# Moving the addition of two cross-block scores from VectorE into TensorE's accumulation, in a gated recurrence of eight heads

**Profiler page.** One profiled execution on the slowest core, in us unless ns is written; L12 is line 12 of the kernel. 1 busy time (PEld: TensorE's weight loads), 2 busy tenths in 40 slices (PEclk: granted clock), 3 DMA queues, 4 the chain that ended last, 5 costly groups with the idle time before them and its releaser, 6 DMA issues. The chain is left out here.

```text
span 1058.9 us, 20362 instructions
## 1 busy us (share of the span) xinstructions
PE 1021.7 (96%) x8176; PEld 964.8 (91%) x8178; DVE 766.7 (72%) x1300; ACT 549.6 (52%) x869; POOL 69.7 (7%) x54
## 2 busy tenths in 40 slices
PE   7999999999899999999999999999998899999997
PEld 5988899997677999999999999999997899999997
DVE  5656676867677667498667878787866559887785
ACT  5544455455555556553555545454674555545441
POOL 4000005000000220000020000000001320000000
PEclk9999999999999999999999999999999999999999
DMA  8544345892111456600464766565531347565641
GB/s 278 160 132 144 123 127 168 225 291 82 40 41 54 146 173 187 199 1 1 138 182 121 206 190 182 175 198 160 146 119 40 93 127 210 170 200 172 198 144 40
DMA packets 184141, 153.08 MB, mean 145 GB/s; under 512 B 12477, under 2 KB 176900, under 8 KB 184068
## 3 DMA queue, kind: packets, MB, share of 16 engines
q1 hardware_dynamic: 183858, 152.01, 47.8%
q10 hardware_dynamic: 210, 0.05, 0.0%
HBM read 148.91 MB, written 1.05 MB: 142 GB/s over the span
## 5 line engine op out<-in xcount | busy, mean ns | idle before, releaser
L447 PE MATMUL bank<-h_high,w_high 128*128 128x256 f32 x1312 | 378.8, 289 | 6.3 <-DVE ffn_normed L1090 2.6
L448 PE MATMUL bank<-h_low,w_high 128*128 128x256 f32 x1312 | 370.9, 283 | 0.0
L449 PE MATMUL bank<-h_high,w_low 128*128 128x256 f32 x1312 | 370.9, 283 | 0.0
L399 ACT ACTIVATE w_high<-ring 128x2048 fp32r<-128x2048 f32 x137 | 261.5, 1911 | 165.4 <-PE bank L449 161.5
L409 DVE TENSOR_TENSOR w_low<-ring,w_high 128x2048 fp32r<-128x2048 f32 x118 | 271.2, 2299 | 32.8 <-ACT w_high L399 32.4
L447 PEld LDWEIGHTS bank<-h_high,w_high 128*128 128x128 f32 x1312 | 251.1, 191 | 13.5 <-issue 9.9
L448 PEld LDWEIGHTS bank<-h_low,w_high 128*128 128x128 f32 x1312 | 251.3, 192 | 0.7 <-issue 0.5
L449 PEld LDWEIGHTS bank<-h_high,w_low 128*128 128x128 f32 x1312 | 251.2, 191 | 0.0
L447 PE MATMUL bank<-ffn_hidden_high,w_high 128*128 (+1 forms) x352 | 99.8, 283 | 2.0 <-DVE ffn_hidden_low L1123 2.0
L448 PE MATMUL bank<-ffn_hidden_low,w_high 128*128 (+1 forms) x352 | 99.6, 283 | 0.0
L449 PE MATMUL bank<-ffn_hidden_high,w_low 128*128 (+1 forms) x352 | 99.6, 283 | 0.0
(11 more groups left out here) (352 smaller groups left out, 1750.4 us busy)
## 6 DMA issues: line engine op xcount, KB each, us to landing
ring<-in_ffn_w_up_dram SPq DMA_DIRECT2D x44, 1024.0 KB, 6.0
ring<-in_ffn_w_down_dram SPq DMA_DIRECT2D x22, 1024.0 KB, 5.0
ring<-in_fox_w_in_dram SPq DMA_DIRECT2D x16, 1024.0 KB, 5.7
ring<-in_hgrn_w_in_dram SPq DMA_DIRECT2D x16, 1024.0 KB, 5.4
ring<-in_nsa_w_in_dram SPq DMA_DIRECT2D x14, 1024.0 KB, 5.5
ring<-in_fox_w_out_dram SPq DMA_DIRECT2D x4, 1024.0 KB, 5.0
ring<-in_nsa_w_out_dram SPq DMA_DIRECT2D x4, 1024.0 KB, 5.0
ring<-in_hgrn_w_out_dram SPq DMA_DIRECT2D x4, 1024.0 KB, 5.0
```

What stands on the lines that cost most here:

```text
L399: i = nc.scalar.activation(dst, src, ACT.Copy)
L447: nc.tensor.matmul(o, ah, bh, start=start, stop=False, **kw)
L448: nc.tensor.matmul(o, ah, bl, start=False, stop=False, **kw)
L449: return nc.tensor.matmul(o, al, bh, start=False, stop=stop, **kw)
```

**Old kernel.**

| | us |
|---|---|
| median of 3 runs (1060.5 to 1061.01) | 1060.7 |
| the profiled execution's own time | 1060.7 |
| its span in the trace | 1058.9 |
| TensorE matmul busy | 1021.7 (96%) |
| VectorE busy | 766.7 (72%) |
| ScalarE busy | 549.6 (52%) |

**Task.**

```python
def _chunk_gated_recurrence(q, k, v, log_f):
    """S_t = diag(exp(log_f_t)) S_{t-1} + k_t v_t^T ; o_t = S_t^T q_t, chunkwise."""
    ...
    def step(state, inp):
        qc, kc, vc, gc = inp
        G = jnp.cumsum(gc, axis=2)
        o_inter = jnp.einsum("bhtd,bhde->bhte", qc * jnp.exp(G), state)
        diff = G[:, :, :, None, :] - G[:, :, None, :, :]
        decay = jnp.where(causal, jnp.exp(jnp.where(causal, diff, 0.0)), 0.0)
        scores = jnp.einsum("bhtd,bhsd,bhtsd->bhts", qc, kc, decay)
        o_intra = jnp.einsum("bhts,bhse->bhte", scores, vc)
        ...
        return new_state, o_inter + o_intra
```

**Change tried.** The seventh level is no longer added by VectorE. ScalarE's copy takes all 256 columns of bank 6 instead of 128 into `scx`, whose two buffers grow into room that was unused. For each of the two token tiles TensorE multiplies `v` of the tile's first 64 keys with the copied seventh level and accumulates it onto the tile's upper 64 output columns. The wait that protects bank 6 from being overwritten is now on ScalarE's copy, where it was on VectorE's addition.

```diff
-        scx = area(2, P)
-        area(2, P)
+        scx = area(2, S)
...
                     if hh and not tt:
-                        pe.wait_ge(o_step, MASKED * (hh - 1) + 1)
+                        pe.wait_ge(cross_in, hh)
                     mm = nc.tensor.matmul(B[6][:, P + tt * HD:P + (tt + 1) * HD], d[:, 6, tk],
                                           d[:, 6, tt * P + HD:(tt + 1) * P], start=True, stop=True)
...
                     c = scx[:, hh % 2, :]
                     for tt in range(TT):
                         nc.tensor.matmul(B[7][:, tt * P:(tt + 1) * P], v[:, tt, cols], sm[:, hh % 2, tt, MASKED * HD:],
-                                         start=True, stop=tt == 0, skip_group_check=True)
-                    mm = nc.tensor.matmul(B[7][:, P:S], v[:, 0, cols], c, start=False, stop=True,
+                                         start=True, stop=False, skip_group_check=True)
+                        nc.tensor.matmul(B[7][:, tt * P + HD:(tt + 1) * P], v[0:HD, tt, cols],
+                                         c[0:HD, P + tt * HD:P + (tt + 1) * HD], start=False, stop=tt == 0,
+                                         skip_group_check=True)
+                    mm = nc.tensor.matmul(B[7][:, P:S], v[:, 0, cols], c[:, 0:P], start=False, stop=True,
                                           skip_group_check=True)
...
-                        nc.scalar.activation(scx[:, hh % 2, :], B[6][:, 0:P], ACT.Copy).then_inc(cross_in, 1)
+                        nc.scalar.activation(scx[:, hh % 2, :], B[6][:, 0:S], ACT.Copy).then_inc(cross_in, 1)
...
                 def add_levels(hh):
                     s = sm[:, hh % 2]
-                    o = s[0:HD, :, MASKED * HD + HD:]
-                    dve.wait_ge(cross_in, hh + 1)
-                    step(nc.vector.tensor_tensor(o, o, B[6][0:HD, P:S].rearrange("p (t i) -> p t i", t=TT), ALU.add))
                     for l in range(MASKED):
```

**Forecast.** The prediction took TensorE to bound the head loop, with the VectorE and ScalarE changes worth nothing. Adding 2.7 us for the added products to 1060.7 us gave 1063.4 us, range 1062.0 to 1064.6 us.

**Effect.** Run time went up by 0.83%.

| | before | after |
|---|---|---|
| median, us | 1060.86 (6 runs, 1059.76 to 1062.16) | 1068.63 (6 runs, 1067.45 to 1075.07) |
| ratio to before, 95% interval | | 1.0083 (1.0067 to 1.0097) |
| the profiled execution's own time, us | 1060.7 | 1070.83 |
| its span, us | 1058.9 | 1069.0 |

The change made the kernel slower, by about 9 us (0.0083 x 1060.86 = 8.8 us, with an interval of 7.1 to 10.3; the two medians differ by 7.8 us). The forecast was 1063.4 us, in a range up to 1064.6.

The account below looks back on a forecast made before the run.

Parts of the forecast that it names:

- TensorE bounds the head loop: Middle of the head loop: TensorE sets the pace, busy in all 6.00 us of a 6 us stretch at clock 1.00.
- VectorE's addition is off the path: Head loop: level sum ends 2.9 us before its outputs begin, so removing about 2.4 us of VectorE buys nothing.
- the wider copy and its wait: ScalarE copy in the head loop, 128 to 256 columns: begins 4.3 us before the waiting cross product, so costs nothing.
- the direction: Whole kernel: slower, chance 0.75, against 0.22 for no difference and 0.03 for faster.
- all eight heads counted: Added products' cost counted for eight heads, including the eighth, whose outputs come inside the equally full dense projection.
- the step that failed: Added products on TensorE: a 64-row load, priced by no row, taken to cost as much as one of 128 rows.
- Its own rival for height: Added products: change of height costs as much as a 128-column record, 0.11 us each, 3.6 us, giving 1064.3 us.
- the plain cost of a 64-column product: Added products on TensorE: two records each, 0.17 us per two or 0.085 us each, four records 0.34 us per head.
- the predicted 2.7 us: Added products on TensorE: 0.34 us per head over eight heads, the whole predicted loss.
- the 0.04 us a record of its lower end: Added products: loads mostly hidden behind neighbours' streams, 32 records add 1.3 us, giving 1062.0 us; no difference had chance 0.22.

**Why the prediction was wrong.**

The main cause: the change adds two products of 64 columns per head to TensorE's stream, so that VectorE is spared an addition. It puts these two products of 64 contraction rows between products of 128 rows, four changes of height per head, and TensorE, which sets the pace, loses about 0.17 us at each. With the two products kept but taken over all 128 rows, a head took 7.21 us instead of 7.88 us and the kernel 1065.66 us, so the changes of height are worth 0.67 us a head, 5.4 us over eight heads, of the 9.0 us by which the head loop grew. The other 0.44 us a head, 3.5 us in all, are the two added products.

- Right: TensorE bounds the head loop, VectorE's addition is off the path, and so are the wider copy and its wait. With only the two products left out of the changed kernel, it took 1060.88 us against 1060.28 us of before, a ratio of 0.9999 (0.9989 to 1.0008), and a head 6.77 us as before.
- Right: the direction, and that the cost lies with the products added on TensorE, with all eight heads counted. The outputs of the eighth head, which stand inside the dense projection behind the loop, took 1.78 us too, against 0.66 us before.
- Wrong, the step that failed: the prediction took a product of 64 rows to cost as much in the stream as one of 128 rows and 64 columns, and said that no row priced it. The change of height stood in its sum at nothing; it measured 5.4 us. Its own rival for height, 0.11 us a record and 1064.3 us in all, priced the records and not the transitions. The runs show that the price hangs on neighbours. One product of before cut from 128 to 64 rows made a head 0.39 us longer and the kernel 1062.82 us against 1060.28 us, although nothing was added. The two half-height products placed side by side, so that a head has two changes instead of four, took 7.55 us a head instead of 7.88 us, and the kernel 1066.39 us.
- What happens at a change: in the kernel before, the weight load of an output product starts 0.11 us ahead of the product, under the one before it. At a change of height it starts within 0.01 us of its product, and the step between pairs of loads grows from 0.22 us to between 0.36 and 0.42 us. The Trainium skill, page TensorEngine Tiling (Array Packing), section Key Properties, says: "Changing tiling mode (not just tile) drains the TensorE". The same page of the Trainium skill lists, in its section Available Configurations, 64x128 beside 128x128. These traces agree as far as they go: they show the load held back at each change, at 0.14 to 0.21 us a change; that the array empties in that time they do not show. The Trainium skill, page TensorE: Matmul & The Clock Gate, section LDWEIGHTS (loading the stationary operand), says that a load's time goes by columns and not by rows. The trace agrees (a median of 184 ns over 64 rows, 188 to 190 ns over 128): the load itself is no longer at a change, it only starts later.
- Mis-sized as well: the plain cost of a 64-column product. The prediction read 0.17 us for its two records from the matmul rows. But with the added products over 128 rows the next pair starts late by what the narrow pair seemed to save (0.28 us instead of 0.22), and the loads advance by 0.22 us a pair whatever the columns. The kernel before shows it as well: twelve records of 64 columns in a row took 1.34 us, 0.11 us each and not 0.085. Two products are 0.44 us a head, not 0.34; over eight heads 3.5 us instead of the predicted 2.7 us.
- The range of 1062.0 to 1064.6 us was too narrow for a step that no row priced, and no row stood behind the 0.04 us a record of its lower end; the cheapest the runs show is 0.11 us. With the measured sizes the sum is 1060.7 + 3.5 + 5.4 = 1069.6 us, against 1068.63 us measured. In executions at full clock, 9 us over before's 1058.32 us gives 1067.3 us where after had 1067.4 to 1067.5 us.

What stays open is small. The timed loss of the version with the added products over 128 rows, 5.2 us (3.6 to 6.8), lies above its loop's 3.5 us; at equal mean clock the loss is 3.5 to 3.8 us, so the rest goes with lower clock, and why its five runs had more of that is not shown. Nor is it shown what TensorE does during the 0.14 to 0.21 us of a change.

**What to carry to other kernels.**

In a TensorE stream that sets the pace, keep the contraction height of neighbouring fp32 products the same: taking the added products over 128 rows saved 0.67 us a head here, and cutting a product to 64 rows cost 0.39 us. The version over 128 rows added in scores that do not belong to the sum; a correct one needs zeros in those rows, and no run here prices writing them. Where half-height products can't be avoided, put them side by side, since the price is for each change and not for each product, and check that the new order still adds where it should. To price an addition to such a stream, read the distance between weight loads behind as well as in front of a like product, and treat a shape that no row shows as unpriced.

**What the runs showed of the hardware that was not expected.**

A change between products of 128 and 64 contraction rows costs 0.19 to 0.21 us going down and 0.14 to 0.19 us going back, at the full granted clock, whether the narrower product is added or replaces a full one. A product with half the rows made the kernel slower by itself, 1062.82 us against 1060.28 us. Fp32 weight loads of 128 columns advance by 0.11 us each in this stream, and the step is the same 0.11 us behind products of 64 columns as of 128: narrowing the product to 64 columns saved nothing.
